# Two routers with all logits ahead of the sum of squares, its last bank added on TensorE, and the residual's transposes between the row transposes

## The diff under test

All eight slices of the logits stand ahead of the sum of squares. GpSimd adds three banks of squares and no halves; TensorE sums two halves of that and two halves of the fourth bank, eight matmuls where there were two. In layer 1 the residual's sixteen transposes (in `residual_rows`, now a function) stand ahead of the last group of four row transposes.

```diff
@@ -357,8 +357,8 @@
             att_pe += ATT_FILL.get(a, []) + [f"T{a}"]
             att_pe += ([f"S{a + 2}"] if a < 14 else []) + ([f"O{a // 2 - 1}"] if a and a % 2 == 0 else [])
         att_pe += ["O7"]
-        router_pe = lambda l: ([f"ss{l}", f"lg{l}"] + [f"tr{l}:{n}" for n in range(4)] + (["raw"] if l else [])
-                               + [f"ct{l}", f"rk{l}"])
+        router_pe = lambda l: ([f"lg{l}", f"ss{l}"] + [f"tr{l}:{n}" for n in range(3)] + (["raw"] if l else [])
+                               + [f"tr{l}:3", f"ct{l}", f"rk{l}"])
         PE = Steps(N["mix0"]["pe"] + ["Z0", "Z1", "RR", "QF0", "CQ", "CK", "QF1", "QA0", "QB0", "QA1", "QB1",
                                       "KN0", "KN1", "KN2", "KN3", "VM0", "VM1", "KF0",
                                       "QT0", "QT1", "QT2", "QT3"] + att_pe + [f"OUT0:{b}" for b in range(4)]
@@ -620,6 +620,12 @@
 
             def sum_squares(e, name, v):
 
+                if e != "mix1":
+                    pool.wait_ge(act_s, A.at(f"{e}:sq1"))
+                    link(nc.gpsimd.tensor_tensor(v[:, 0, :], v[:, 0, :], v[:, 1, :], ALU.add))
+                    pool.wait_ge(act_s, A.at(f"{e}:sq2"))
+                    nc.gpsimd.tensor_tensor(v[:, 0, :], v[:, 0, :], v[:, 2, :], ALU.add).then_inc(pool_s, G.done(name))
+                    return
                 for b in range(1, 4):
                     pool.wait_ge(act_s, A.at(f"{e}:sq{b}"))
                     link(nc.gpsimd.tensor_tensor(v[:, 0, :], v[:, 0, :], v[:, b, :], ALU.add))
@@ -947,25 +953,21 @@
                 e_ = f"ffn{l}"
                 pe.wait_ge(router_in, 16)
                 for k in range(DC):
-                    if k == 6:
-                        pe.wait_ge(pool_s, G.at(f"sum{l}"))
-                        sums_of_squares(wk[1], sq).then_inc(pe_s, PE.done(f"ss{l}"))
                     pe.wait_ge(dve_s, V.at(f"{e_}:xn{k // 2}"))
                     for c in range(TC):
                         last = nc.tensor.matmul(wk[0][:, c * 64:c * 64 + NR], xnT[:, k, tok(c)], wr[:, l, k, :],
                                                 start=(k == 0 and c == 0), stop=(k == DC - 1), skip_group_check=True)
                 last.then_inc(pe_s, PE.done(f"lg{l}"))
+                pe.wait_ge(pool_s, G.at(f"sum{l}"))
+                pe.wait_ge(act_s, A.at(f"{e_}:sq3"))
+                for c in range(TC):
+                    for n, (b, half) in enumerate(((0, 0), (0, 1), (3, 0), (3, 1))):
+                        last = nc.tensor.matmul(wk[1][:, c:c + 1], sq[:, b, half * SEQ + c * P:half * SEQ + (c + 1) * P],
+                                                ones, start=(n == 0), stop=(n == 3))
+                last.then_inc(pe_s, PE.done(f"ss{l}"))
                 row_banks = (2, 3, 1, 2)
-                for n in range(4):
-                    if n == 2:
-                        pe.wait_ge(act_s, A.at(f"{e_}:std"))
-                    if n == 3:
-                        pe.wait_ge(act_s, A.at(f"{e_}:xs0"))
-                    for i in range(4):
-                        last = nc.tensor.transpose(wk[row_banks[n]][:, i * P:(i + 1) * P],
-                                                   xnT[:, 4 * (n % 2) + i, tok(n // 2)], ident)
-                    last.then_inc(pe_s, PE.done(f"tr{l}:{n}"))
-                if l == 1:
+
+                def residual_rows():
 
                     pe.wait_ge(act_s, A.at(f"{e_}:raw3"))
                     for c in range(TC):
@@ -976,6 +978,17 @@
                                                         start=(i == 0), stop=False, skip_group_check=True)
                     last.then_inc(pe_s, PE.done("raw"))
 
+                for n in range(4):
+                    if n == 2:
+                        pe.wait_ge(act_s, A.at(f"{e_}:std"))
+                    if n == 3 and l == 1:
+                        residual_rows()
+                    if n == 3:
+                        pe.wait_ge(act_s, A.at(f"{e_}:xs0"))
+                    for i in range(4):
+                        last = nc.tensor.transpose(wk[row_banks[n]][:, i * P:(i + 1) * P],
+                                                   xnT[:, 4 * (n % 2) + i, tok(n // 2)], ident)
+                    last.then_inc(pe_s, PE.done(f"tr{l}:{n}"))
                 def keep_running(bank, n, cols):
                     for _ in range(n):
                         nc.tensor.matmul(wk[bank][:, 0:cols], ident, small[:, 0:cols], start=True, stop=True)
```

## The program it belongs to

```python
def _rms(x):
    xf = x.astype(jnp.float32)
    return xf * lax.rsqrt(jnp.mean(jnp.square(xf), axis=-1, keepdims=True) + EPS)

def hier_moe(h, w_rg, b_rg, w_re, b_re, w_gate, w_up, w_down):
    ...
    g_logits = (xt @ w_rg).astype(jnp.float32) + b_rg.astype(jnp.float32)
    g_prob = jax.nn.softmax(g_logits, axis=-1)
    g_sel = jnp.argmax(g_logits, axis=-1).astype(jnp.int32)
    ...
    e_logits = jnp.take_along_axis(e_all, g_sel[:, None, None], axis=1)[:, 0]
    top_p, top_j = lax.top_k(jax.nn.softmax(e_logits, axis=-1), TOP_K)
    gate = p_g * top_p / jnp.sum(top_p, axis=-1, keepdims=True)
    ...
    out = expert_dispatch(xt, eid, gate, w_gate, w_up, w_down)
    return out.reshape(b, s, d)

def reference(...):
    for layer in range(DEPTH):
        ...
        x = x + hier_moe(rmsnorm(x, ln_ffn[layer]), w_rg[layer], b_rg[layer], w_re[layer],
                         b_re[layer], w_gate[layer], w_up[layer], w_down[layer])
```

## Where the time went without the edit

| what | before |
| --- | --- |
| median of 3 runs | 1246.35 us (1245.83 to 1248.02) |
| profiled execution, span | 1246.2 us |
| PE busy | 945.1 us (76%) |
| DVE, ACT, POOL busy | 333.7, 278.5, 45.5 us |
| HBM read | 453.50 MB, 365 GB/s over the span |
| chain that ended last: DMA, PE | 44%, 44% |

### Profiler output for the unedited kernel

How to read it: one execution, slowest core, us unless ns; L and a number is a source line. 1 busy time by engine, 2 the same in 40 slices (tenths; PEclk the granted TensorE clock), 3 DMA queues, 4 the chain that set the end, 5 groups by cost and what they waited for, 6 DMA issues and landing times.

```text
span 1246.2 us, 29232 instructions
## 1 busy us (share of the span) xinstructions
PE 945.1 (76%) x13270; PEld 739.7 (59%) x13270; DVE 333.7 (27%) x713; ACT 278.5 (22%) x545; POOL 45.5 (4%) x68
## 2 busy tenths in 40 slices
PE   9999878656566665768999999968757666757665
PEld 6878756535354544546798888846535443535443
DVE  3666312101110111113764554312111111111112
ACT  5654411000000000003644445401100000000002
POOL 1043100000000000000100000100000000000000
PEclk9999889979796989879999999889988797879877
DMA  9456899999999999999853534999999999999995
GB/s 336 170 201 272 323 428 425 426 426 425 427 426 428 425 426 425 427 426 423 368 207 135 203 135 169 405 428 425 424 428 425 427 426 427 427 426 426 426 427 222
DMA packets 40381, 456.45 MB, mean 366 GB/s; under 512 B 4784, under 2 KB 5952, under 8 KB 13888
## 3 DMA queue, kind: packets, MB, share of 16 engines
q1 hardware_dynamic: 40032, 454.01, 87.6%
q0 software_dynamic: 224, 0.55, 0.2%
HBM read 453.50 MB, written 1.05 MB: 365 GB/s over the span
## 4 chain that ended last, share of the span: by engine, by line
DMA 44%; PE 44%; another core or an unknown queue 4%; DVE 3%; issue 2%; ACT 1%; POOL 1%; SPq 0%; DVEq 0%; PEldq 0%; ACTq 0%; POOLq 0%
DMA ring<-in_w_down 21%; DMA ring<-in_w_gate 12%; PE wk L1097 9%; DMA ring<-in_w_up 8%; PE wk L1130 5%; PE wk L655 3%; PE wk L659 3%; PE wk L658 3%; PE wk L1081 3%; DMA ring<-in_units_o 2%; PE total L655 2%; PE total L659 2%; PE total L658 2%; PE total L1025 1%
## 5 line engine op out<-in xcount | busy, mean ns | idle before, releaser
L1097 PE MATMUL wk<-ring,xg 128*32 128x128 f32 x8192 | 296.4, 306 | 158.5 <-DMA ring<-in_w_up 83.3
L1097 PEld LDWEIGHTS wk<-ring,xg 128*32 128x32 f32 x8192 | 255.6, 123 | 208.8 <-DMA ring<-in_w_up 95.1
L1130 PE MATMUL wk<-ring,hidT 128*32 128x256 f32 x2048 | 160.5, 466 | 115.1 <-DMA ring<-in_w_down 88.1
L1130 PEld LDWEIGHTS wk<-ring,hidT 128*32 128x32 f32 x2048 | 72.6, 129 | 186.4 <-issue 165.1
L1892 DVE TENSOR_TENSOR hid<-wk,act_g 128x128 f32<-128x128 f32 x64 | 24.0, 375 | 420.4 <-ACT act_g L1468 420.4
L1468 ACT ACTIVATE act_g<-wk 128x128 f32<-128x128 f32 x64 | 17.7, 277 | 447.9 <-PE wk L1097 447.9
L1482 ACT ACTIVATE ye<-wk 32x256 f32<-32x256 f32 x124 | 46.2, 373 | 284.8 <-PE wk L1130 284.1
L1906 DVE COPY ye<-wk 32x256 f32<-32x256 f32 x124 | 52.6, 424 | 209.9 <-PE wk L1130 209.1
L1643 DVE TENSOR_TENSOR slot_parts<-ring,slot_parts 128x1024 fp32r<-128x1024 f32 (+1 forms) x82 | 98.2, 1246 | 26.4 <-ACT slot_parts L1316 26.2
L1316 ACT ACTIVATE slot_parts<-ring 128x1024 fp32r<-128x1024 f32 (+1 forms) x82 | 83.0, 1070 | 36.2 <-PE wk L655 18.7
L1081 PEld LDWEIGHTS wk<-sel,scaled_rows 128*128 128x128 f32 x512 | 60.3, 196 | 11.7 <-issue 9.4
(11 more groups left out here) (306 smaller groups left out, 1168.9 us busy)
## 6 DMA issues: line engine op xcount, KB each, us to landing
ring<-in_w_gate SPq DMA_DIRECT2D x64, 2048.0 KB, 49.0
ring<-in_w_up SPq DMA_DIRECT2D x64, 2048.0 KB, 49.8
ring<-in_w_down SPq DMA_DIRECT2D x62, 2048.0 KB, 48.7
ring<-in_units_o SPq DMA_DIRECT2D x11, 2048.0 KB, 8.2
ring<-in_w_out_o SPq DMA_DIRECT2D x4, 2048.0 KB, 7.7
ring<-in_w_in_e SPq DMA_DIRECT2D x3, 2048.0 KB, 17.7
ring<-in_w_out_e SPq DMA_DIRECT2D x2, 2048.0 KB, 12.4
ring<-in_w_down SPq DMA_DIRECT2D x4, 1024.0 KB, 47.4
```

The lines of the kernel that those rows point to most:

```text
L1097: last = nc.tensor.matmul(wk[0][32 * j:32 * j + 32, part * P:(part + 1) * P], xe[:, k, :], w_[:, k, j * P:(j + 1) * P], start=(k == 0), st ...
L1130: last = nc.tensor.matmul(wk[3][32 * j:32 * j + 32, 0:256], hidT[:, k, :], wd[:, k, j * 256:(j + 1) * 256], start=(k == 0), stop=(k == 3))
```

## Forecast, written ahead of the run

The prediction took the stream of weights to bound the layer once a router ends. It added 0.5 us in layer 0 to 2.9 and 0.5 us, making 3.9 us, so 1250.2 us, with a range from 1246.8 to 1252.2.

## Measured

The edit hardly moved the run time (+0.29%).

| what | before | after |
| --- | --- | --- |
| median | 1245.83 us (1244.82 to 1248.02, 5 runs) | 1249.33 us (1248.91 to 1250.52, 5 runs) |
| ratio, 95% interval | | 1.0029 (1.0019 to 1.0040) |
| span of the profiled execution | 1246.2 us | 1247.5 us |
| its start to layer 0's first logit | 129.4 us | 128.7 us |
| router 0: first logit to first gather | 15.15 us | 14.92 us |

The kernel became slower by 3.5 us. The two profiled executions differ by 1.3 us only: a run's time stands 1.8 us over its span, so the profile of before belongs to its run of 1248.02 us, the slowest of its five and 2.2 us over its median, and that of after to the run of 1249.33 us, its median. The table shows where they differ: 4.14 us more in layer 1's router, 0.23 us less in layer 0's, and 2.6 us less in the other three stretches, which the diff does not touch.

A forecast was written before the change was run, and what follows sets the result against it.

The forecast's parts named there:

- A later router moves the end, since the weights bound the layer behind it.: Behind each router: the weights bound the layer, so a later router moves the end by its whole delay.
- Layer 0: 16 records at 0.24 us after the logits, 0.5 us later in all.: Layer 0's router: logits at the high clock, then 16 records at 0.24 us, move its end from 136.4 to 136.9 us.
- Layer 1: twelve records more at the low clock, 2.9 us.: Layer 1's router: 12 more records of the sum of squares, 0.24 us each at granted clock 0.50, make it 2.9 us later.
- The logits wait for deviation and reciprocal, 0.5 us.: Layer 1's router: the logits now wait for deviation and reciprocal, about 0.5 us more.
- The residual's place, 0.5 us.: Layer 1's router: 16 transposes ahead of the last row transpose delay ScalarE's last eviction and the exponentials by about 0.5 us.
- A clock that stays high would make it not slower.: Both routers: at a high clock 16 records cost 1.85 us, layer 0 gains about 1 us, and the time is 1245.8 us.
- the 0.4 us that it lets layer 1 lose then: Layer 1's router: its loss of about 0.4 us if the clock stays high.

## Afterwards

### Why the prediction was right, and where its terms were off

It forecast a loss of 3.9 us, to 1250.2 us; measured were 3.5 us, 1249.33 against 1245.83 us.

The main cause by the medians is the one it named first: the sum of squares as eight matmuls instead of two, on the path of layer 1's router. With the logits ahead but two matmuls, the kernel took 1245.39 us; with the same order and eight matmuls 1247.49 us, 2.1 us more. With the eight matmuls in layer 0 alone it took 1245.68 us, no more than before (1246.03 us beside all three) and by its interval at most 0.9 us more, so most of the loss is put down to layer 1, which was not run by itself. The rest is put down to the residual's transposes ahead of the last row transposes: the whole change stands 0.0029 to 0.0030 over before, and with these transposes put back behind it stands 0.0014 over, a difference of some 2 us with an uncertainty of nearly as much, and the trace shows 1.05 us of it as a wait of VectorE for the exponentials, in the whole change and in the residual's move alone (0.74 us in a second execution of the whole change), where there was none before. With that uncertainty it is not shown by how much the first cause is the larger.

Point by point:

- *A later router moves the end, since the weights bound the layer behind it.* This held. In the profiled execution of the change the DMA engines stood still for about 4.2 us from 804 to 812 us; before, it was under a microsecond. In the eight profiled executions, those of the experiments among them, this standstill grows with the length of layer 1's router.
- *Layer 0: 16 records at 0.24 us after the logits, 0.5 us later in all.* This term was mis-sized and had the wrong sign. The records took 3.16 us, not 3.84, because some ran before the clock fell at 132.6 us, and the router ended 0.23 us earlier: 14.92 against 15.15 us. In three other executions with the same edit it took 13.43, 13.47 and 14.96 us. That this gain reaches the end is not shown: with the edit in layer 0 alone the kernel took 0.3 us less than before, with an interval from 1.4 us less to 0.9 us more.
- *Layer 1: twelve records more at the low clock, 2.9 us.* In the profiled execution the sum took 3.55 us where it took 0.99, so 2.56 us; the row transposes began 2.26 us later. That was an execution with an early fall of the clock, and its time was the median. With the residual put back, one execution paid little for the records (1.93 us) and its router was shorter than before, 13.40 us against 13.67; its time was about its kernel's median too.
- *The logits wait for deviation and reciprocal, 0.5 us.* The wait is there, 0.53 us from the end of the sum (793.10 us) to VectorE's first scaled logit (793.63 us), but it is not on the path of that execution: the choice of experts ended at 797.92 us, and TensorE was busy with transposes until 799.06 us. It can be where the transposes meet a higher clock: with 128 columns in place of one in each matmul of the sum, TensorE waited 1.48 us for the choice. What took its place in the whole change is the longer low clock: from the first row transpose to the experts' counts it took 6.10 us instead of 5.36, 0.74 us more for the same transposes.
- *The residual's place, 0.5 us.* Mis-sized: from the counts to the gather it took 3.99 us instead of 2.85, 1.14 us more; by itself the move lengthened the router by 1.15 us.
- *A clock that stays high would make it not slower.* The runs speak against it: in two executions the clock stayed high through the sum (with the residual put back) or through most of it (the whole change a second time), and their times, 1247.74 and 1248.11 us, still lay 1.7 and 2.4 us over the medians of before. In both it fell near the sum's end, so a clock that stays high through the whole router was not seen. The prediction gives no working for the 0.4 us that it lets layer 1 lose then. The prediction took one fall of the clock for the rule, where its moment differs between executions.

In this execution layer 1 lost 2.26 + 0.74 + 1.14 = 4.14 us, and layer 0 gained 0.23, which makes 3.91 us. The mechanism, a later router of layer 1 that the stream of weights passes on to the end, was right; that the sum came so near is in part luck. The four terms named (0.5 in layer 0; 2.9, 0.5 and 0.5 in layer 1) add up to 4.4 us, and the sum as written, 0.5 + 2.9 + 0.5, leaves one of them out. Layer 0, the records and the wait came out 0.5 to 0.7 us lower each, the residual 0.6 us higher, and the longer low clock, 0.74 us, had no term.

What stays open: how much of the 3.5 us is the count of records and how much the low clock on which they fall. With 128 columns in place of one behind each of the 16 loads, the profiled execution had the low clock for 3.4 us around layer 1's sum and for 3.4 us more at the first gathers, the two of the whole change for 10.2 and for 3.4 us, and the kernel still took 2.9 us more than before (1.6 to 4.1).

Nor do the traces show the medians' 3.5 us one for one. Both routers together took 28.82 us in the execution of before, 28.36 us with the residual put back and 28.01 us in the second execution of the whole change, and no execution of before near its median was traced. With the eight matmuls in both routers some runs also end up to 2.9 us over their span, where all 51 runs of before beside the experiments stood 1.8 or 1.9 us over it; why is not known.

### What to carry to other kernels

To take a wait away by moving the last additions onto the engine that waited, first count their records on its path: here a wait of 1.6 us in one layer, and none in the other, was paid for with twelve weight loads in both. A group of work moved ahead in one engine's order pushes back the group that it passes; look whose chain hangs on that one, here the exponentials. Where the clock changes within the stretch, read several executions before a price per record is fixed, and trace one near the median of each kernel.

### What the runs showed of the hardware

A matmul of one column took as long as its weight load: 16 records of the sum took 1.93 us where the granted clock was 1.00, 0.12 us each, and 3.55 us where it was 0.50 (their loads 3.53 us), 0.22 us each. With 128 columns instead of one they took 3.43 us, for the most part at the low clock, no more than with one. The Trainium skill, "TensorE: Matmul & The Clock Gate", section "LDWEIGHTS (loading the stationary operand)", gives a load's time as its columns over 1.2, in ns, an estimate of 107 ns for 128; the trace comes near it at the high clock (0.12 us), and at the low one it is nearly twice that (0.22 us).

The granted clock fell at another point in two executions of the same code: 2.8 us after layer 1's first logit in one execution of the whole change, when about three quarters of its 32 records of logits were done, and 5.0 us after in another, with about three quarters of the sum done. In both, TensorE had been busy from the first logit on, without a gap, with loads of 128 columns and matmuls of 36 or of one. The Trainium skill, "TensorE: Matmul & The Clock Gate", section "What's actually happening", says that the monitor behind the clock runs free of the kernel, so that the moment at which the clock rises for its first matmuls shifts by 500 ns either way. These two executions show a shift too, but of the fall, and by over 2 us.
